# Gate blocks of four keys, gated in place, and another split of the weighted one-hot rows

## The diff under test

The scratch `G` holds blocks of four key-1 values instead of two, so that a partition's run in it is 1 KB instead of 512 bytes, and `experts` loads a block in every second group. The gate is multiplied into the buffer of the gates itself, from PSUM (where gelu now writes) or from the loaded hidden values; the separate buffers `e_a` go. In `build_gates` a token's matmul writes every fourth float of its bank, and ScalarE's evacuation reads the bank in order and writes runs of four floats. ScalarE makes 9 of the 16 weighted rows of a step instead of 5, VectorE 7 instead of 11.

```diff
+KEYS_G = 4
...
-        R_ACT = 5
+        R_ACT = 9
...
-                        last = nc.tensor.matmul(psum[:, n // 4, (n % 4) * NK:(n % 4 + 1) * NK],
+                        last = nc.tensor.matmul(psum[:, n // 4, :].rearrange("p (k t) -> p t k", t=4)[:, n % 4, :],
                                                 one2[s][:, n, :], one1[s][:, n, :], start=True, stop=True)
...
-                            nc.scalar.activation(gt[b % 2][:, :, r * R + 4 * n:r * R + 4 * n + 4].rearrange("p k t -> p t k"),
-                                                 psum[:, n, :].rearrange("p (t k) -> p t k", t=4),
+                            nc.scalar.activation(gt[b % 2][:, :, r * R + 4 * n:r * R + 4 * n + 4],
+                                                 psum[:, n, :].rearrange("p (k t) -> p k t", t=4),
                                                  ACT.Copy).then_inc(evac[n], 1)
...
-                             gt[b % 2].rearrange("p (g j) t -> p g (j t)", j=2)).then_inc(stored[b % 2], 16)
+                             gt[b % 2].rearrange("p (g j) t -> p g (j t)", j=KEYS_G)).then_inc(stored[b % 2], 16)
...
-        gt = sb("e_g", [P, TD // TG, 2, TG])
-        av = [sb(f"e_a{j}", [P, TD]) for j in range(2)]
+        gt = sb("e_g", [P, TD // TG, KEYS_G, TG])
...
+        def gated(g, j):
+
+            return gt[:, :, 2 * g % KEYS_G + j, :]
...
                 def load_gates(g):
                     for j in range(2):
-                        sp.wait_ge(a_mul[j], g)
-                    sp.dma_start(gt[:], scr["G"][g]).then_inc(g_in, 16)
+                        sp.wait_ge(a_lo[j], g)
+                    sp.dma_start(gt[:], scr["G"][g * 2 // KEYS_G]).then_inc(g_in, 16)
...
-                    load_gates(g)
+                    if 2 * g % KEYS_G == 0:
+                        load_gates(g)
...
                 def hidden(g, j):
...
-                    pe.wait_ge(gelu[j], g - SHORT)
+                    pe.wait_ge(a_mul[j], g)
...
-                    nc.scalar.activation(ah[g % 2][j][:], av[j][:], ACT.Copy).then_inc(a_hi[j], 1)
+                    nc.scalar.activation(by_block(ah[g % 2][j][:]), gated(g, j), ACT.Copy).then_inc(a_hi[j], 1)
...
-                    act.wait_ge(a_lo[j], g)
-                    nc.scalar.activation(av[j][:], psum[:, j, :], ACT.Gelu).then_inc(gelu[j], 1)
+                    nc.scalar.activation(psum[:, j, :], psum[:, j, :], ACT.Gelu).then_inc(gelu[j], 1)
...
                 def weigh(g, j):
-                    dve.wait_ge(g_in, 16 * (g + 1))
+                    dve.wait_ge(g_in, 16 * (2 * g // KEYS_G + 1))
                     if g < SHORT:
                         dve.wait_ge(u_in[j], 16 * (g + 1))
-                        dve.wait_ge(a_lo[j], g)
                         src = ur[j].rearrange("p k e -> p (k e)")[:, 0:TD]
                     else:
                         dve.wait_ge(gelu[j], g - SHORT + 1)
-                        src = av[j][:]
...
+                        src = psum[:, j, :]
+                    nc.vector.tensor_tensor(gated(g, j), by_block(src), gated(g, j), ALU.mult).then_inc(a_mul[j], 1)
...
-            "G": nc.dram_tensor("s_G", (NK // 2, P, TD // TG, 2, TG), F32).ap(),
+            "G": nc.dram_tensor("s_G", (NK // KEYS_G, P, TD // TG, KEYS_G, TG), F32).ap(),
```

More of the change, by code:

```diff
@@ L1997, in bank, with by_block @@
             return (2, 6, 3, 7, 2, 4, 3, 5)[q]
+        def by_block(ap):
+            return ap.rearrange("p (b t) -> p b t", t=TG)
+        def gated(g, j):
+            return gt[:, :, 2 * g % KEYS_G + j, :]
         dots = {}
@@ L2287, in weigh @@
                         dve.wait_ge(gelu[j], g - SHORT + 1)
-                        src = av[j][:]
-                    nc.vector.tensor_tensor(av[j].rearrange("p (b t) -> p b t", t=TG), src.rearrange("p (b t) -> p b t", t=TG),
-                                            gt[:, :, j, :], ALU.mult).then_inc(a_mul[j], 1)
+                        src = psum[:, j, :]
+                    nc.vector.tensor_tensor(gated(g, j), by_block(src), gated(g, j), ALU.mult).then_inc(a_mul[j], 1)
                 def split_a(g, j):
                     dve.wait_ge(a_hi[j], g + 1)
-                    nc.vector.tensor_tensor(al[g % 2][j][:], av[j][:], ah[g % 2][j][:].bitcast(F32),
+                    nc.vector.tensor_tensor(by_block(al[g % 2][j][:]), gated(g, j), by_block(ah[g % 2][j][:].bitcast(F32)),
                                             ALU.subtract).then_inc(a_lo[j], 1)
```

## The computation

```python
t1, i1 = lax.top_k(s1, PEER_TOPK)            # key 1 and key 2 of each head
t2, i2 = lax.top_k(s2, PEER_TOPK)
cand_i = i1[..., :, None] * PEER_N_KEYS + i2[..., None, :]
top_s, top_pos = lax.top_k(cand_s, PEER_TOPK)
expert = jnp.take_along_axis(cand_i, top_pos, axis=-1)
gate = jax.nn.softmax(top_s, axis=-1)
h = jnp.einsum('td,ted->te', xb, u[eb])      # the chosen experts' neurons
a = jax.nn.gelu(h, approximate=False) * gb
y = jnp.einsum('te,ted->td', a, v[eb])
```

## Where the time went without the edit

| what | value |
|---|---|
| median of three runs | 3067.59 us (3065.72 to 3067.85) |
| the profiled execution | 3062.79 us, its span 3061.1 us |
| TensorE busy | 2617.2 us, 85% of the span |
| VectorE busy | 2307.9 us, 75% |
| ScalarE busy | 1049.6 us, 34% |
| GpSimd busy | 1620.0 us, 53% |
| DMA | 833.44 MB in 309,808 packets, 272 GB/s on the mean |
| first to last evacuation of the gate stage (starts) | 1018.0 to 1357.2 us |
| loads of the gates from `G` | 64 of 512 KB, 5.0 / 9.0 / 16.7 us to landing (least, median, most) |

### Profiler output for the unedited kernel

How to read it: one execution, slowest core, us unless ns; L and a number is a source line. 1 busy time by engine, 2 the same in 40 slices (tenths; PEclk the granted TensorE clock), 3 DMA queues, 4 the chain that set the end, 5 groups by cost and what they waited for, 6 DMA issues and landing times.

```text
span 3061.1 us, 40460 instructions
## 1 busy us (share of the span) xinstructions
PE 2617.2 (85%) x14808; PEld 2033.3 (66%) x14808; DVE 2307.9 (75%) x4894; ACT 1049.6 (34%) x1649; POOL 1620.0 (53%) x1187
## 2 busy tenths in 40 slices
PE   7998788889996565644678999999999999999996
PEld 5886676778775565542445767777767777677775
DVE  4512667657999899965777778777778777789999
ACT  4412334333544676751112222322222322222322
POOL 0010011024887555545666666677666767766774
PEclk9999899999998787876889999999999999999999
DMA  4323222131111799999999999999999999999995
GB/s 129 127 81 118 85 87 87 45 119 52 58 59 36 260 300 309 322 296 373 379 383 387 391 386 382 401 394 397 387 394 376 408 404 409 391 382 347 366 377 209
DMA packets 309808, 833.44 MB, mean 272 GB/s; under 512 B 26128, under 2 KB 114640, under 8 KB 309616
## 3 DMA queue, kind: packets, MB, share of 16 engines
q0 software_dynamic: 150864, 548.60, 46.7%
q1 hardware_dynamic: 158752, 282.31, 26.1%
HBM read 771.93 MB, written 58.88 MB: 271 GB/s over the span
## 4 chain that ended last, share of the span: by engine, by line
PE 18%; DVE 12%; DMA 12%; POOL 8%; issue 5%; ACT 0%; SPq 0%; DVEq 0%; ACTq 0%; POOLq 0%
DMA e_u_row<-in_u,ids 11%; POOL hold L2081 5%; DVE e_u_row L2319 3%; PE psum L2157 3%; PE psum L2124 3%; PE psum L2158 3%; PE psum L2159 3%; PE psum L2125 3%; PE psum L2126 2%; PE psum L2172 2%; POOL e_u_row L2072 2%; DVE e_y L2309 2%; DVE e_u_row L2328 1%; DVE e_vl L2277 1%; DVE hold L2328 1%
## 5 line engine op out<-in xcount | busy, mean ns | idle before, releaser
L2072 POOL DMA_INDIRECT e_u_row<-in_u,ids x384 | 485.6, 1265 | 330.3 <-DVE ids L2319 236.3
L2319 DVE CUSTOM_DVE_ANT_0 e_u_row<-e_u_row,hold 128x1024 f32<-128x1024 f32 x384 | 468.3, 1224 | 242.6 <-DMA e_u_row<-in_u,ids 242.0
L2157 PE MATMUL psum<-e_vh,e_ah 128*128 128x512 f32 x1024 | 420.7, 411 | 102.1 <-DVE e_y L2309 82.6
L2081 POOL DMA_INDIRECT hold<-in_v,ids x376 | 435.5, 1158 | 134.4 <-issue 108.8
L2158 PE MATMUL psum<-e_vl,e_ah 128*128 128x512 f32 x1024 | 409.2, 400 | 0.0
L2159 PE MATMUL psum<-e_vh,e_al 128*128 128x512 f32 x1024 | 407.4, 398 | 0.0
L2124 PE MATMUL psum<-x1d,e_uh 128*128 128x512 f32 x864 | 341.0, 395 | 0.0
L2125 PE MATMUL psum<-x1d,e_uh 128*128 128x512 f32 x864 | 337.2, 390 | 0.0
L2157 PEld LDWEIGHTS psum<-e_vh,e_ah 128*128 128x128 f32 x1024 | 198.1, 193 | 209.2 <-DVE e_y L2309 109.9
L2126 PE MATMUL psum<-x1d,e_ul 128*128 128x512 f32 x864 | 336.3, 389 | 0.0
L2309 DVE TENSOR_TENSOR e_y<-e_y,psum 128x512 f32<-128x512 f32 x464 | 299.7, 681 | 13.1 <-PE psum L2159 13.1
(11 more groups left out here) (407 smaller groups left out, 5628.9 us busy)
## 6 DMA issues: line engine op xcount, KB each, us to landing
e_vr<-in_v SPq DMA_DIRECT2D x128, 512.0 KB, 6.7
e_ur<-in_uT SPq DMA_DIRECT2D x108, 512.0 KB, 7.2
s_G<-g_tile SPq DMA_DIRECT2D x8, 4096.0 KB, 27.0
e_g<-s_G SPq DMA_DIRECT2D x64, 512.0 KB, 9.0
ids<-in_w_ch SPq DMA_DIRECT2D x17, 512.0 KB, 4.1
s_ch<-p_out POOLq DMA_DIRECT2D x16, 512.0 KB, 3.3
hold<-in_wq SPq DMA_DIRECT2D x16, 512.0 KB, 4.4
hold<-in_v,ids POOLq DMA_INDIRECT x476, 8.7
```

Of the source, the lines that this page charges most:

```text
L2072: pool.indirect_dma_start(out=u_ring[n % U_RING][:], out_offset=None, in_=io["u"], in_offset=bass.IndirectOffsetOnAxis(ap=id_u[:, s, k:k + ...
L2081: pool.indirect_dma_start(out=v_ring[m % V_RING], out_offset=None, in_=io["v"], in_offset=bass.IndirectOffsetOnAxis(ap=id_v[:, t:t + 1], a ...
L2157: nc.tensor.matmul(acc, ah[s][j][:, r], vh[s][j][:, c], start=(first and j == 0), stop=False)
L2319: nc.vector.tensor_tensor_reduce(row, row, xs[:, s, :], 1.0, 0.0, ALU.mult, ALU.add, hs[:, s, k:k + 1]).then_inc(dotted, 1)
```

## Forecast, written ahead of the run

VectorE was taken to bound the gate stage and TensorE the expert stage from about 1,700 us; 29 us from gate steps plus some 4 us in the last store, with little from the experts, gave 3,034 us, range 3,012 to 3,066.

## Measured

The edit cost 0.69% of the run time.

The changed kernel takes 3,081.2 us against 3,065.7 us in the same comparison (medians of five runs each): ratio 1.0069, 95% interval 1.0055 to 1.0083. It is slower, where 3,034 us had been forecast. The profiled execution took 3,079.44 us.

What follows compares the result with a forecast made beforehand.

Steps and rivals of the forecast that it cites:

- VectorE sets the pace of the gate stage, and four rows fewer save it 1.06 us a step: Gate stage, 1,010 to 1,365 us: VectorE fills nearly all of a 10.8 us step; losing four of eleven weighted rows saves 1.06 us.
- The evacuation falls from 1.09 to about 0.6 us: Gate stage, ScalarE: writing runs of four floats cuts each evacuation from 1.09 to about 0.6 us, so four take 2.4 us.
- evacuations that stay at 1.09 us, the other way to slower: Gate stage: evacuations stay at 1.09 us, ScalarE needs 11.2 us a step, kernel near 3,070 us; no separate chance, slower 0.15 overall.
- 9.9 us a step, 29 us saved in 32 steps: Gate stage: ScalarE about 9.2 us, VectorE about 9, nearly balanced; a step takes 9.9 instead of 10.8 us, saving 29 us.
- Some 4 us less in the last gate store: End of the gate stage: the last gate store, with longer runs, saves some 4 us.
- The expert stage gives little: Expert stage: TensorE busy throughout from about 1,700 us, operands a group ahead; a few us of new waits against a few saved.
- in-place gating moves nothing on the path: Expert stage: multiplying the gate in place leaves the time-setting path unchanged, no gain or loss.
- The way to slower: matmuls that write every fourth float at half pace: Gate stage: sixteen matmuls take 11.2 us, a step about 13.5 us, kernel about 3,155 us; no separate chance, slower 0.15 overall.

## Afterwards

### Why the prediction was wrong

The forecast was 3,034 us, faster; the kernel took 3,081 us, 0.7% slower. Two causes make the outcome. In the gate stage, ScalarE's copy of the next `u` block came to stand behind nine weighted rows, so that VectorE's waits grew by as much as its work shrank. In the expert stage, gates loaded as 1 MB in every second group make VectorE late in freeing PSUM banks for TensorE, which cost 13.7 us from the first gating of group 16 to that of group 53. The span of the profiled execution grew by 16.7 us: these 13.7 us and 5.7 us of the gate stage, less some gains elsewhere. With the copy moved ahead of the weighted rows alone the kernel took 3,053.7 us (ratio to before 0.9969); with blocks of two keys alone, 512 KB loaded for each group, 3,065.1 us (1.0019); with both 3,037.0 us (0.9939). That is 19 us less than the kernel before took beside it, 3,056.1 us, of the 33 us that had been forecast.

- *VectorE sets the pace of the gate stage, and four rows fewer save it 1.06 us a step.* Right where VectorE waits for nothing: of the four steps of a block of 64 tokens, the last two fell from 9.6 or 9.7 us to 8.6 and 8.9 us on average.
- *The evacuation falls from 1.09 to about 0.6 us.* Right: 589 ns. The Trainium skill, in "SBUF — State Buffer" under "Specifications (TRN2)", gives SBUF lines of 16 bytes, each of which needs at least two accesses for full bandwidth; runs of four floats fill such a line. The trace agrees: 1,093 ns with single floats 256 bytes apart, 589 ns with runs of four. So evacuations that stay at 1.09 us, the other way to slower, did not come; its sum was also off, as 11.2 us a step instead of 10.8 us makes 13 us in 32 steps, about 3,080 us and not 3,070 us.
- *9.9 us a step, 29 us saved in 32 steps.* This is the first step that failed. It took the larger of two engines' sums of busy time and some slack, and nothing for what one waits for in the other's order. The first step of a block went from 12.5 to 14.7 us and the second from 11.2 to 11.5 us, because in the whole stage VectorE's wait for the copy grew from 12.6 to 39.5 us and that for gathered rows from 14.3 to 23.1 us. From first to last key-1 row the stage took 340.4 us where it had taken 334.7 us. Two thirds of the 29 us were reached with another order: with the copy ahead of the weighted rows the same work took 314.9 us, 19.8 us less than before. All that VectorE still waited for there, between 1,050 and 1,350 us, was gathered rows, 32.0 us against 10.6 us before; that the rest of the 29 us went into this wait is argued from that line, and no run removed it.
- *Some 4 us less in the last gate store.* It did not come: the last store landed 17.9 us after its issue before and 19.8 us after, though the median of the eight fell from 27.0 to 19.4 us.
- *The expert stage gives little: TensorE is busy throughout and its operands are made a group ahead; a few us of waits before and after that stretch.* This is the second step that failed. The operands were ahead, but TensorE also needs free PSUM banks, and these wait for VectorE, in the order of VectorE's work, behind gathered rows that land later behind the burst. The loss lies inside the stretch that was taken as safe: 13.7 us from the first gating of group 16 to that of group 53. TensorE's matmuls waited 16.9 us there for `y` additions where they had waited 6.9 us, and most of the other 3.7 us is an estimated 3.4 us from its granted clock, which was at the lower of its two levels, 1.2 GHz, for 10.2 us around such waits where it had been for 3.4 us. Loads of 512 KB for each group bring this back to 6.9 us and groups 16 to 53 from 973.1 to 958.6 us; two such loads back to back in every second group raise the wait to 14.2 us again and the kernel to 3,083.6 us (ratio 1.0076). That in-place gating moves nothing on the path was right: it stayed in the kernel whose groups took 958.6 us, against 959.4 us before.
- *The way to slower: matmuls that write every fourth float at half pace.* It did not happen: 340 ns on the mean against 348, the shortest 274 ns in both. The Trainium skill, in "PSUM — Partial Sum Buffer" under "Specifications (TRN2)", says that any non-contiguous pattern slows matmuls significantly; for these of 128 columns at a step of 16 bytes the trace does not agree.

How the burst reaches TensorE can be read from the traces, at 18 loads, those for even groups between the first gatings of groups 16 and 53. Three kernels load 512 KB for each group there: the kernel before, the one with only blocks of two keys put back, and the one with both mends. In them the gathered rows of `u` that are issued in the first 10 us behind such a load land 10.2 to 10.3 us after their issue on the mean, of those whose landing the trace shows. In the three with 1 MB at once (the changed kernel, the one with only the copy moved, and the one with two blocks back to back) they land 11.5 to 11.8 us after it. VectorE's waits for rows that end 10 to 20 us behind the load are 46.9 to 51.9 us in the first three and 70.1 to 78.1 us in the others; TensorE's waits for `y` that end 20 to 30 us behind it are 4.5 to 5.3 us and 9.2 to 14.2 us. VectorE's wait for rows over the whole stretch hides this (1,810 to 2,765 us: 149.2 us before, 164.4 after, 149.0 with the copy moved, where the loss remained): rows issued 30 to 40 us behind the load land sooner with the burst, 7.8 to 8.1 us after their issue against 8.8 to 9.0 us.

What stays open is why the gathered rows keep VectorE waiting longer in the gate stage. A second buffer, to spread a block of four over two groups, was not tried.

### What to carry to other kernels

When work moves from the busiest engine to an idler one, look for what stands behind it in the receiver's order: a short copy that the first engine needs once in a while can return the whole gain as a wait, and sums of busy time do not show it. Halving the number of loads at equal bytes made bursts here; where an engine takes gathered rows in order and other loads run beside them, try spreading the loads evenly. For an engine that is busy throughout, check who frees its outputs as well as who makes its inputs.

### What was not expected of the hardware

Loading half of each 1 KB run, 512 bytes out of every 1 KB, made the load of 512 KB land in 14.8 us on the median instead of 8.9 us with contiguous blocks, and the kernel 3.3% slower than before; two such loads together landed in 18.1 us each. A matmul's output with a step of four floats in PSUM cost nothing that shows (340 ns on the mean against 348, the shortest 274 ns in both). Gathered rows issued in the first 10 us behind the issue of 1 MB of gates landed in 11.5 to 11.8 us on the mean, whether it was one load or two back to back; behind one of 512 KB they landed in 10.2 to 10.3 us.
